# Memory stage re-ordered on all engines, with six of its first loads behind the branch between head and tail programs

## The diff under test

The loads of x blocks 1 to 4 and of weight pieces 0 and 1 leave the common start: each program issues them after the branch, the head as x 1, 2, 3, w 0, w 1, x 4, the tail as x 1, w 0, w 1, x 2 to 7. Block 5 of the head is loaded after all weights. In the head's start the projections of K and Q are cut by heads and mixed with transposes, V projections and the scores; the second half of the output gate of block 0 moves into the loop. In the steps of blocks that a core owns, the numerator, the next Q projection, the two halves of the update (with projections put between them), the projections and the transposes stand in a new order on every engine. The square of a block is made three blocks ahead of the transpose rather than two. The wkb copy and the normaliser's first read become calls of their own. One weight piece of the tail is cast on VectorE instead of ScalarE.

```diff
@@ mem_pe, start of the head
             logits(0)
+            xpose(2, TB)
             logits(1)
-            xpose(2, TB)
             xpose(3, RB[0])
             logits(2)
+            logits(3)
+            QK_proj(0, (1,), (0, 1))
             xpose(4, TB)
-            logits(3)
+            QK_proj(0, (1,), (2,))
             logits(4)
-            QK_proj(0, (1,))
+            QK_proj(0, (1,), (3,))
+            QK_proj(0, (0,), (0,))
             k_trans(0)
+            QK_proj(0, (0,), (1, 2))
             gate_sums(0, SB1)
-            QK_proj(0, (0,))
+            QK_proj(0, (0,), (3,))
+            V_proj(0, 0)
             scores(0)
-            for c in range(2):
+            V_proj(0, 1)
+            for c in range(1, 3):
                 for hv in range(2):
                     V_proj(c, hv)
             O_proj(0, 0)
-            for hv in range(2):
-                V_proj(2, hv)
-            O_proj(0, 1)
@@ mem_pe, steps of own blocks
+            if s.own_c and cn is not None:
+                numerator(c)
+                QK_proj(cn, (0,))
+                if v_done:
+                    scores(cn)
+                    k_trans(cn)
+                    update(c, 0)
+                    O_proj(c + (c > 0), (c == 0))
+                    for b in s.gq:
+                        logits(b)
+                    update(c, 1)
+                    if c == 0:
+                        O_proj(cn, 0)
+                else:
+                    V_proj(cn, 0)
+                    for b in s.gq:
+                        logits(b)
+                    update(c, 0)
+                    scores(cn)
+                    k_trans(cn)
+                    V_proj(cn, 1)
+                    update(c, 1)
+                    O_proj(cn, 0)
+                if s.tails:
+                    xpose(s.tails[0], TB)
+                O_proj(cn, 1)
...
@@ mem_dve, steps of own blocks
+            if s.own_c and cn is not None:
+                norm_read(c)
+                if s.late is not None:
+                    gate_log(s.late)
+                update(c, 0)
+                mask_scores(cn)
+                k_out(cn)
+                if c:
+                    num_norm(c)
+                elif head:
+                    cast(11)
+                update(c, 1)
...
@@ mem_act, steps
-            if s.tails:
-                square(s.tails[0] + 2)
...
+            if s.tails and s.own_n:
+                square(s.tails[0] + 3)
@@ first_sp
         e.dma_start(out=cst0.ap, in_=cst0_d[:, :]).then_inc(*cst0_ld.inc(0))
-        load_x(e, 1)
-        load_w(e, 0)
-        load_x(e, 2)
-        load_x(e, 3)
-        load_x(e, 4)
-        load_w(e, 1)
@@ mem_sp
         if head:
+            for b in range(1, 4):
+                load_x(e, b)
+            load_w(e, 0)
+            load_w(e, 1)
+            load_x(e, 4)
             for j in range(2, 12):
                 load_w(e, j)
-                if j == 8:
-                    load_x(e, 5)
+            load_x(e, 5)
...
         else:
-            for b in range(5, 8):
+            load_x(e, 1)
+            load_w(e, 0)
+            load_w(e, 1)
+            for b in range(2, 8):
                 load_x(e, b)
```

More of the change, by code:

```diff
@@ L633, in mem_pe @@
             v_done = head and c < 2
+            if s.own_c and cn is not None:
[25 more added lines that the diff above has]
+                if s.late is not None:
+                    gate_sums(s.late, SB1 if s.late in SUM_IN_SB1 else TB)
+                for b in s.tails[1:]:
+                    xpose(b, SB1)
+                if next_tile(c):
+                    QK_proj(c + 2, (1,))
+                continue
             if s.own_c:
-                for b in s.gq:
-                    logits(b)
                 numerator(c)
@@ L859, in mem_act @@
                 cast_of_scaled(s.tails[1])
+            if s.own_c and cn is not None:
+                if s.late is not None:
+                    gate_ln(s.late)
+                num_squares(c)
+                QK_out(cn, (0,))
+                if not v_done:
+                    V_out(cn, 0)
+                    V_out(cn, 1)
+                scale_state(cn)
+                if s.gs is not None:
+                    gate_tanh(s.gs)
+                if len(s.tails) == 1:
+                    cast_of_scaled(s.tails[0] + 1)
+                if c == 0:
+                    square(6)
+                    O_out(c, 1)
+                O_out(cn, 0)
+                O_out(cn, 1)
+                if c == 0:
+                    square(7)
+                if s.gs is not None:
+                    gate_exp(s.gs)
+                if s.late is not None:
+                    gate_weights(s.late)
+                if s.tails:
+                    square(s.tails[0] + 3)
+                for b in s.tails[1:]:
+                    if x_T(b) is xT_act:
+                        e.wait_ge(*xT_pe.at(b))
+                        e.activation(out=xnT(b * P, P), in_=bank(SB1).bitcast(BF16).rearrange("p (a b) -> p a b", a=KC),
+                                     func=AF.Copy).then_inc(*xT_act.inc(b))
+                    cast_of_scaled(b + 1)
+                    square(b + 3)
+                if next_tile(c):
+                    QK_out(c + 2, (1,))
+                if s.late is not None:
+                    gate_fox(s.late)
+                continue
             if s.own_c:
[L861 to L864, removed]
+                num_squares(c)
             elif s.own_n:
@@ L916, in mem_act, with mean_squares @@
                 gate_fox(s.late)
-    SUM_IN_SB1 = {0} | {s.late for s in STEPS if s.late is not None and not s.own_n}
+    SUM_IN_SB1 = {0} | {s.late for s in STEPS if s.late is not None and (not s.own_n or (s.own_c and len(s.tails) < 2))}
     def mem_dve(e):
         due = []
-        def mean_squares():
-            while due:
+        def mean_squares(upto=NB):
+            while due and due[0] <= upto:
                 b = due.pop(0)
@@ L1136, in mem_dve @@
             scale_norm(0)
+            for j in range(8, 11):
+                cast(j)
             square_of(5)
[L1138 to L1143, removed]
         else:
@@ L1172, in mem_dve, with after @@
             gate_weights(0)
[L1173 removed]
+            gate_wkb(0)
             scale(8)
             square_of(9)
[L1176 removed]
+            square_of(10)
+        fox, pending = [None, 0], []
+        def after(s):
+            if s.ip == 4:
+                e.wait_ge(*cst1_ld.at(0))
+                e.tensor_scalar(out=hn_pp, in0=hn_pp, scalar1=0.5, scalar2=None, op0=ALU.mult).then_inc(*gate_dve.inc("hn"))
+            if s.ip >= LATE_END:
+                if fox[0] is None:
+                    fox[:] = [(g for part in (fox_scan, fox_bias) for g in part()), 10 + NT]
+                n = -(-fox[1] // max(1, NB - 2 - s.ip))
+                for _ in range(n):
+                    next(fox[0], None)
+                fox[1] -= n
@@ L1177, in mem_dve @@
         for s in STEPS:
             c, cn = s.c, s.cn
+            if s.own_c and cn is not None:
+                norm_read(c)
+                if s.late is not None:
+                    gate_log(s.late)
[7 more added lines that the diff above has]
+                update(c, 1)
+                if pending:
+                    gate_wkb(pending.pop())
+                if c:
+                    mean_squares()
+                if s.gs is not None:
+                    gate_add(s.gs)
+                scale_norm(cn)
+                if c == 0:
+                    scale(5)
+                    square_of(6)
+                    mean_squares()
+                    num_norm(c)
+                    square_of(7)
+                if len(s.tails) == 2 and c:
+                    scale(s.tails[1])
+                if c:
+                    ha_out(c)
+                if s.tails:
+                    xT_out(s.tails[0], TB)
+                if c == 0:
+                    scale(s.tails[1])
+                    ha_out(c)
+                if s.gs is not None:
+                    gate_cap(s.gs)
+                if s.late is not None:
+                    gate_weights(s.late)
+                    pending.append(s.late)
+                if len(s.tails) == 1:
+                    scale(s.tails[0] + 1)
+                if s.tails:
+                    square_of(s.tails[0] + 3)
+                for b in s.tails[1:]:
+                    scale(b + 1)
+                    square_of(b + 3)
+                after(s)
+                continue
@@ L1215, in mem_dve @@
                 gate_weights(s.late)
+                gate_wkb(s.late)
             if s.gs is not None:
@@ L1219, in mem_dve @@
                 scale(s.tails[0] + 1)
-            if s.own_c and s.fresh and s.late is not None:
-                gate_log(s.late)
             if s.own_n and s.late is not None:
                 gate_weights(s.late)
+                gate_wkb(s.late)
             if s.tails:
-                square_of(s.tails[0] + 2)
```

(3 more changed lines are left out.)

154 lines of the change are left out of this document (70 added, 84 removed).

## The program it belongs to

```
h    = rmsnorm(x, norm_mix_pre)              # (4, 4096, 1024), eps 1e-6
proj = h @ w_in                              # q_m k_m (512 each), v_m o_m (1024 each), i f gates (4 each), FoX, merge gates
log_i = 15*tanh((i_m + b_i)/15);  log_f = log_sigmoid(15*tanh((f_m + b_f)/15))
# mLSTM per chunk, 4 heads, q,k of 128, v of 256:
s    = (q_c k_c^T) * w_intra                 # causal
num  = s v_c + w_inter * (C q_c);   den = sum(s) + w_inter * (n . q_c)
h_a  = num / max(|den|, exp(-m))
C    = a*C + sum_s wk_s v_s k_s^T;  n = a*n + sum_s wk_s k_s
h_a  = rmsnorm(h_a, ml_head_norm) * sigmoid(o_m)
# then FoX attention on h, merge = sig(g_a)*(h_a@w_a) + sig(g_b)*(h_b@w_b), x += rmsnorm(merge@w_out), ConvFFN
```

## Where the time went without the edit

| what | value |
|---|---|
| time, median of 3 | 1573.65 us (1573.58 to 1573.91) |
| profiled execution | 1572.8 us |
| its span, slowest core (core 3, tail) | 1571.2 us |
| spans of head cores 0, 2, 4, 6 | 1567.9, 1569.7, 1569.2, 1570.5 us |
| spans of tail cores 1, 3, 5, 7 | 1570.2, 1571.2, 1569.4, 1570.0 us |
| PE busy in the whole span, core 3 | 1513.2 us (96%) |
| core 0, PE busy in 60 to 80, 80 to 100, 120 to 140 us | 12.45, 17.23, 14.05 of 20 us |
| core 1, PE busy in 40 to 60, 60 to 80, 80 to 100 us | 15.62, 16.49, 18.10 of 20 us |
| core 0, first projection of keys begins (L503) | 25.17 us |
| core 3, first projection of keys begins (L473) | 21.95 us |
| core 0, DMA in 10 to 20 us | 1.00 busy, 340 GB/s |

### Profiler output for the unedited kernel

One profiled execution on the slowest core, in us unless ns is written; L12 is line 12 of the kernel. 1 busy time (PEld: TensorE's weight loads), 2 busy tenths in 40 slices (PEclk: granted clock), 3 DMA queues, 4 the chain that ended last, 5 costly groups with the idle time before them and its releaser, 6 DMA issues.

```text
span 1571.2 us, 35111 instructions; the slowest of 8 cores (1567.9 to 1571.2 us)
## 1 busy us (share of the span) xinstructions
PE 1513.2 (96%) x12084; PEld 931.9 (59%) x12084; DVE 682.4 (43%) x1386; ACT 976.0 (62%) x1919; POOL 368.3 (23%) x495
## 2 busy tenths in 40 slices
PE   4889999999999999999999999999998999999998
PEld 2445555557777777777777765555544544455463
DVE  4666445452222222222222222322277858649493
ACT  4675557566888888888888884222266536436262
POOL 1010002010101111111111013323274334334343
PEclk9999999999999999999999999999998999999999
DMA  9652005001515362525232316222176644346361
GB/s 293 211 184 71 18 18 68 21 22 24 68 34 67 52 92 51 74 49 61 48 54 49 83 29 151 86 89 108 57 224 242 235 120 155 104 144 202 112 191 41
DMA packets 106150, 157.21 MB, mean 100 GB/s; under 512 B 73328, under 2 KB 75632, under 8 KB 102384
## 3 DMA queue, kind: packets, MB, share of 16 engines
q1 hardware_dynamic: 75616, 129.07, 26.8%
q0 software_dynamic: 30208, 25.69, 11.6%
q10 hardware_dynamic: 144, 0.10, 0.0%
HBM read 159.04 MB, written 27.79 MB: 119 GB/s over the span
## 4 chain that ended last, share of the span: by engine, by line
PE 86%; ACT 4%; issue 3%; DVE 3%; DMA 2%; POOL 1%; SPq 0%; DVEq 0%; ACTq 0%; POOLq 0%
PE psum L2036 15%; PE psum L1726 11%; PE psum L473 10%; PE psum L1483 10%; PE psum L1459 10%; PE psum L1445 9%; PE psum L2056 8%; PE psum L1439 7%; PE psum L503 3%; ACT arena L1562 2%; DMA arena<-x 1%; PE psum L1831 1%; PE psum L438 1%; PE psum L573 1%; DVE arena L1020 1%
## 5 line engine op out<-in xcount | busy, mean ns | idle before, releaser
L1562 ACT ACTIVATE arena<-psum,arena 128x384 bf16<-128x384 f32 (+4 forms) x872 | 506.3, 593 | 85.8 <-PE psum L1459 54.6
L1483 PE MATMUL psum<-arena 128*128 128x129 bf16 x2856 | 304.8, 220 | 0.3 <-POOL arena L1659 0.2
L1459 PE MATMUL psum<-arena 128*128 128x384 bf16 (+4 forms) x872 | 288.5, 331 | 3.8 <-ACT arena L1562 3.2
L1570 DVE CAST arena<-psum 128x512 bf16<-128x512 f32 (+3 forms) x170 | 106.0, 624 | 409.0 <-PE psum L1445 251.8
L1483 PEld LDWEIGHTS psum<-arena 128*128 128x128 bf16 x2856 | 218.8, 98 | 86.3 <-issue 0.9
L2036 PE MATMUL psum<-arena 128*128 128x384 bf16 (+2 forms) x1408 | 253.8, 344 | 8.7 <-DVE arena L1890 3.5
L1445 PE MATMUL psum<-arena 128*128 128x512 bf16 (+3 forms) x832 | 238.6, 350 | 0.0
L2151 DVE SCALAR_TENSOR_TENSOR arena<-psum,arena 128x383 f32<-128x383 f32 (+2 forms) x352 | 219.0, 646 | 43.0 <-POOL arena L2220 15.3
L2036 PEld LDWEIGHTS psum<-arena 128*128 128x128 bf16 x1408 | 138.9, 99 | 123.5 <-issue 15.6
L473 PE MATMUL psum<-arena 128*128 128x512 bf16 x880 | 204.4, 383 | 3.6 <-ACT arena L712 2.0
L1726 PE MATMUL psum<-arena 128*128 128x416 bf16 (+1 forms) x984 | 174.4, 340 | 0.5 <-POOL arena L1623 0.5
(11 more groups left out here) (149 smaller groups left out, 1416.9 us busy)
## 6 DMA issues: line engine op xcount, KB each, us to landing
arena<-wup_scr SPq DMA_DIRECT2D x88, 512.0 KB, 4.2
arena<-x SPq DMA_DIRECT2D x34, 512.0 KB, 4.3
arena<-w_merge SPq DMA_DIRECT2D x32, 512.0 KB, 5.7
arena<-w_mem SPq DMA_DIRECT2D x12, 1024.0 KB, 8.8
wup_scr<-w_up POOLq DMA_DIRECT2D x11, 1024.0 KB, 9.1
arena<-w_fox POOLq DMA_DIRECT2D x24, 256.0 KB, 10.0
arena<-x SPq DMA_DIRECT2D x6, 1024.0 KB, 8.3
out<-arena SPq DMA_DIRECT2D x12, 512.0 KB, 2.8
```

Of the source, the lines that this page charges most:

```text
L1459: e.matmul(bank(lgb)[:, 0:a.hi - a.c0], lhsT=kT[s_].ap[:, a.j * P:(a.j + 1) * P], rhs=qT[s_].ap[:, eb0 * P + a.c0:eb0 * P + a.hi], start=T ...
L1483: ins = e.matmul(bank(acc[i // 2])[:, (i % 2) * 129:(i % 2) * 129 + 129], lhsT=pt.ap[:, i * P:(i + 1) * P], rhs=vx[s_].ap[:, a.j, :], star ...
L1562: e.activation(out=pT[n % 6].ap[:, a.c0:a.hi], in_=bank(LG[n % 2])[:, 0:a.hi - a.c0], func=AF.Exp, scale=QSCALE, bias=bias_c.ap[:, n % NSH ...
L1570: e.tensor_copy(out=o_, in_=i_).then_inc(*prj_dve.inc(pc.m))
```

## Timing with the edit

Change in run time: -0.48%.

The changed kernel took 1565.62 us (median of 7 runs), the kernel before 1573.91 beside it: the ratio is 0.9952, with a 95% interval of 0.9941 to 0.9963, so it is 8.3 us faster at the median (7.1 us against 1572.70, the median of 17 further runs of the kernel before). The profiled execution took 1565.38 us.

A forecast was written before the change was run, and what follows sets the result against it. Kernel taken as TensorE-bound nearly everywhere, with idle time winnable in the memory stage. Tails gain about 10 us, heads about 12, so the tail sets the end: 1573.65 - 9.5, about 1564 us, range 1557 to 1572.

The forecast's parts named there:

- The frame: Whole kernel: only TensorE's idle time in the memory stage, first 300 us or so, is winnable; smaller head or tail gain decides.
- The step that failed: Tail start: with only x 0 and two small loads ahead of the branch, fetch and start come 4 to 6 us sooner.
- a way to the other side: Tail start: fetch takes 11.4 us whatever is queued, weights come some 6 us late; about 1578 us, chance 0.09 slower.
- My reading of the branch: Tail start: load queue's return at 18.70 us and GpSimd's 10.95 us idle are the far program's fetch, queued behind loads.
- The tail's steady waits: Tail's memory stage: of 7.9 us (L438) and 3.2 us (L573), earlier squares and work between updates take about half, 5 us.
- the rival: Tail start, from the follow-ups: cast on VectorE and early V projection carry the gain; undoing them costs 4 to 6 us.
- The heads: Heads' memory stage: key projections 2 to 3 us earlier, some 10 us of waits gone, together about 12 us.
- The three waits of the steps: Heads' steps: update's 11.0 us for numerator readers, scores' 3.7 for Q, transposes' 7.6; some 10 of 22 us should go.

## Review

### Why the prediction was right

The forecast was 1564 us, with a range of 1557 to 1572; 1565.62 was measured. Its total rests on a right frame and on one term that was wrong, made up by others that were too small. That these cancelled was luck: the forecast took 4 to 6 us of the tails from an earlier start, which gave nothing, and 5 us from their steady waits, where 8.7 us were won.

**The frame: TensorE's idle time in the memory stage is what can be won, later stages keep it, and the smaller gain of heads and tails sets the time. It held.** The tails' memory stage ended 8.7 us earlier (347.4 to 338.7 us on the mean of the four cores), the slowest core moved by 8.3 us at the median. The heads won three times as much, 20.7 us of span, and all of it beyond the tails' is idle time at the end. With the tails' decisive part alone put into the kernel before, the tails came to a mean of 1562.3 us, but the time was 1568.99, held up by the heads. So both sides' gains were needed, and the tails' is the measured one. One thing was missing in the frame, the clock: before, the granted clock fell once on each tail between 50 and 60 us, after only on one of the four, which is worth some 1.3 us of the 8.7 on the mean (an estimate from what the granted clock lacked, 1.7 us before and 0.4 after).

**The step that failed: the tail starts 4 to 6 us earlier because fewer loads stand ahead of the branch, and keeps that.** The first transpose came 3.0 us earlier on the mean of four tails (17.7 to 14.7 us). But at the first update nothing of it was left: 50.9 us with 1.7 us more work done, for 49.2. The load queue passes the same branch. It came back at 9.73 us on core 3, so x 1 and the first weights were issued then and not from 2.45 us on, and ScalarE waited 7.3 us for blocks of x and 2.5 for a weight piece, waits that the kernel before had not. I had priced this only as a way to the other side, for a branch as slow as before; it also holds for a faster one. With the loads alone put back in front of the branch, the tails' memory stage ended 2.4 us earlier still (336.3 us) and the kernel's time was the same, 1565.47 us. With the new loads alone in the kernel before, it was slower, 1578.38 us. In this kernel the loads' move is a cost to the tails.

**My reading of the branch (the fetch of the far program waits behind the loads) held for the load queue and in a small part for the engines that compute.** The load queue's gap, from its last issue ahead of the branch to the first behind it, was 13.6 us on the mean of the four tails before and 13.4 in the changed kernel with the loads put back, nine loads ahead in both; it was 8.1 us in the changed kernel and 7.8 with the new loads alone, three ahead. GpSimd takes the branch at 0.7 us. In the old program it began the tail's part after 11.2 us, and after 8.9 with the new loads alone; in the changed program after 9.3 with the loads put back, and after 8.1 without. Its range on single cores is wide (8.31 to 10.96 us with the loads put back). The first transpose moved by 1.2 us when only the loads were put back in the changed kernel (14.7 to 15.9) and by 2.2 when only they were moved in the kernel before (17.7 to 15.5). So the loads account for 1.2 to 2.2 of the 3.0 us; what made the rest was not found. The Trainium skill, Runtime: NRT & Kernel Launch, section Instruction fetch mechanics, has it that a taken branch to a target outside the fetched window forces a DMA fetch of the target before execution can go on. The trace agrees in kind: GpSimd's gap in the changed kernel was 3.76, 3.02, 3.47 and 6.36 us on heads, whose program comes first, and 6.99, 8.69, 8.50 and 8.31 on tails.

**The tail's steady waits: "squares a block further ahead and work between the updates" should save about 5 us. The sum was too small and the mechanism half right.** The steps of the blocks that the tail does not own became 7.5 us shorter, the owned ones 1.2. The distance did what I expected of it: with three blocks ahead in place of two and the old places kept, the transposes' wait for the scaled block fell from 4.7 to 1.0 us. But it brought no time by itself. TensorE then waited elsewhere (2.6 us at an update for VectorE, whose list now stood still for the later square), the granted clock fell on all four tails, and the memory stage ended at 345.4 us, for 343.9 with two blocks ahead. The rest came from places in two lists, which I had not counted. On ScalarE the square used to stand behind the cast and ahead of the next K copy, and now fills the hole between the two V copies; TensorE's waits for K copies went from 2.0 to 0.2 us. Also on ScalarE the tanh of the gates stood between the V copies and held up the second one; it now stands behind it, and a wait of 1.5 us at one update is gone on every tail. On VectorE the mean square used to stand ahead of the update, where it waited 14 times and 16.6 us for ScalarE on core 3, and now stands behind it, where that wait is gone; in these steps of the old kernel no wait of TensorE over 0.15 us is put down to VectorE's update, so what this place cost it by itself is not shown. The update's wait for ScalarE's V copies, which I had hoped to halve, went from 3.2 to 0.7 us. The transposes' wait went from 5.1 to 3.5 us in the changed kernel, and to 2.3 with the loads put back, so the late loads gave back part of it.

**The main cause of the measured time is this re-ordering in the tail's steps: squares three blocks ahead and in ScalarE's hole, mean squares behind the update, the tanh behind the second V copy. With it alone the tails' memory stage got 6.8 us shorter (347.4 to 340.6), and with it undone the changed kernel lost 5.2 us of it (338.7 to 343.9) and 3.9 us of time.** In the second pair the clock lacked the same 0.4 us on both sides, and TensorE's waits rose by 5.1 us, so there the loss is waits alone. The places were always moved together, so the shares of ScalarE's two and VectorE's one are known only by the waits that TensorE's rows put down to each; no run moved the tanh alone, or the squares without it. Whether two blocks ahead in the new places would do as well stays open too. The cast moved to VectorE and the V projection made early, the rival, are worth 0.8 us. The pieces do not add up to 8.7 exactly: 5.2 (squares) and 0.8 (start work) and 1.2 (own steps), less 2.4 (loads), is 4.8, while the squares alone gave 6.8. One piece changes what the others have left to remove (with the start work undone the wait for V copies rose from 0.7 to 2.6 us and the transposes' fell from 3.5 to 1.0), and the clock fell in some of these kernels and not in others.

**The heads: I expected 12 us, 2 to 3 from the start and 10 from the waits in the steps.** The direction and the places were right, the size was not: their memory stage ended 19.2 us earlier (311.0 to 291.8), 7.7 of it before the first numerator (60.6 to 52.8 us). The key projections began 3.3 us earlier, near the 2 to 3 expected. The three waits of the steps that I had counted lost what I expected, 10.5 us on core 0 (22.3 to 11.8): the update's wait for VectorE went from 11.0 us to 0.3, the scores' from 3.7 to 0.7, while the transposes' rose from 7.6 to 10.8. What I left out were TensorE's smaller waits, of the projections for copies and of the gate logits above all: all its waits on core 0 up to 400 us sum to 49.6 us before and 29.0 after, 20.6 less. None of this changed the forecast, since the tails set the end.

### What to carry to other kernels

An in-order engine list is a schedule: a small operation that waits for another engine belongs behind the work that others wait for, and into a hole that its engine has anyway. Waits of the engines that are not the bottleneck show where to look, as the 16.6 us on VectorE and the tanh's 2.29 us on ScalarE did; what they are worth is read from the bottleneck's own waits, here 0.3 to 1.5 us at a time and 10.2 us in all. Moving one operation earlier can only move the wait: count all waits of the bottleneck afterwards, and its clock beside them. Where two programs share the metric, price both and count the smaller gain. Before a load is put behind a branch, look at when the loading queue itself gets past it.

### What the runs showed of the hardware that was not expected

- The queue that only issues loads pays for the branch too, and paid more with more loads issued ahead of it: on tails 13.6 us with nine loads ahead and 8.1 with three; on heads, whose program comes first, 7.2 (5.0 to 9.4 on single cores) and 4.7 (means of four cores, from the last issue ahead of it to the first behind it). On core 3 before, the trace showed it as 7.28 to 18.70 us.
- The granted clock fell after short waits of TensorE in some kernels and not in others. On core 3 with the squares' change alone it was at the lower of its two levels, 1.2 GHz (0.50), in 50 to 55 us, after TensorE had been busy for 2.70 of 5 us; with three blocks ahead in the old places it fell to 0.50 there just behind a wait of 3.0 us, and lacked 3.4 us on each of the four tails. With two blocks ahead, and 9.4 us of waits in all, three of the four tails kept 1.00 throughout these steps.
- The spread between tail cores does not come from the memory stage alone. With the loads put back, cores 1 and 3 reached FoX at 338.0 and 336.0 us and ended at 1563.9 and 1556.5, with mean granted clocks of 0.995 and 1.000. A clock lower by 0.005 over 1564 us is some 8 us (an estimate from rounded clocks), of the order of what lies between them: a gain of 2 us on the mean of the tails can vanish in the slowest one.
